# Gate and up projections by 2x2 block products in a two-layer inference step; down in four chunks

## Chip, cores and metric

One core of a Trainium2 chip runs the whole program. The metric is the device time of one execution in microseconds; lower is better.

## What is computed

One step of a small hybrid decoder: an HGRN2 layer, then a forgetting-attention layer, each followed by a dense SwiGLU block. The change lies in the two SwiGLU blocks.

```
D_MODEL = 1024; D_FF = 2816            # 576 tokens: 512 of a prompt, 64 of samples
def swiglu_ffn(x, g, w_gu, w_down):
    h = rmsnorm(x, g) @ w_gu           # w_gu: 1024 x 5632, gate and up side by side
    a, b = jnp.split(h, 2, axis=-1)
    return (jax.nn.silu(a) * b) @ w_down
...
x = x + o @ w_out                      # the "o" units below: mixer or attention output
x = x + swiglu_ffn(x, ffn_norm[layer], w_gate_up[layer], w_down[layer])
```

## The kernel before

Activations stand transposed: features on the 128 partitions, the 576 tokens (T) as columns, in two PSUM banks of 288 (HALF). Precision comes from splitting: every operand is rounded to fp32r (high) and the rest is kept as another fp32r tile (low), so that each product is three matmuls, high x high, high x low, low x high, of 128x128 weights against 288 columns, twice for the two halves. D_MODEL is KD = 8 tiles, D_FF is KF = 22.

`trunk` runs once for each layer (t0, then t1) as a list UNITS, one output tile of 128 features each: 8 "o" units, then g and u for each of 22 hidden tiles, then for each of 8 output tiles "d" and "D", the two halves of the hidden tiles. In t0 another 25 units follow (f, q, k, v: attention inputs). All engines run through the list in its order and meet by semaphores:

- SyncE (line 1844) loads a unit's weights, 512 KB, into one of two halves of the ring wraw, once GpSimd has finished with the unit two before.
- ScalarE rounds them to wh (round_weights, line 1944), two units ahead; after a gate unit it applies silu (line 1972). stream (lines 1950 to 1960) scales, rounds and squares the tiles of x after an o or D unit.
- GpSimd subtracts, wl = wraw - wh (line 2020).
- TensorE runs a unit: 8 tiles x 3 x 2 = 48 matmuls for o, g, u, and 66 for d and D (line 1901). mean (line 1881) gives the sum of squares for the norm, root takes its root on ScalarE.
- VectorE (lines 2029 to 2081) adds a finished tile to x, makes its low part, scales the gate by rstd before and after silu (lines 2062, 2066), multiplies gate by up (2076), rounds (2079) and takes the low part of the hidden tile (2081).

t1 also turns each finished tile back on TensorE (turn_out, lines 1915, 1916) and stores it.

## Time and profile before

| | us |
|---|---|
| median of 3 runs | 1867.31 |
| lowest and highest | 1866.49, 1870.87 |
| profiled execution, its span | 1864.6 |

The profile is of one execution; its page gives the span, from the first to the last instruction, as that execution's own time, and no other. Against the median of the runs the span is 2.7 us short. Engines in the rows: PE is TensorE's matmuls, PEld its weight loads, DVE is VectorE, ACT ScalarE, POOL GpSimd, SP SyncE. "L2066" is line 2066 of the kernel. A matmul row gives the latency of each (about 296 ns); their distance is what counts when many stand in a row.

### The profile page before, as it was taken

The numbers are of one execution on the slowest core, as the hardware profiler recorded it, in microseconds if no ns is written. First come the engines' busy times: TensorE is split into PE (matmuls) and PEld (weight loads), VectorE is DVE, ScalarE is ACT, GpSimd is POOL, SyncE is SP. The second block draws the span as 40 slices with busy tenths as digits, with TensorE's granted clock in tenths as the row PEclk, the third lists the DMA queues.
The fourth block names the chain that finished last, engine by engine and source line by source line (L and its number), as shares of the span: only waits on it lengthen the run. The fifth ranks groups of instructions, "written<-read, shape, count | busy, mean of one in ns | idle before, by whom it ended". The sixth has DMA issues, their size and how long they took to land. (4 is left out here: it accounts for less than half of the span.)

```text
span 1864.6 us, 41136 instructions
## 1 busy us (share of the span) xinstructions
PE 1815.1 (97%) x17185; PEld 1692.6 (91%) x17185; DVE 913.6 (49%) x1392; ACT 694.5 (37%) x1097; POOL 582.0 (31%) x298
## 2 busy tenths in 40 slices
PE   8999998999999999999998999999989999999998
PEld 7999997999999999999997677777779999999998
DVE  4757766345555521145653466655543555554000
ACT  5365455431221222245632555555544212222111
POOL 3333221243333343333531011221113333333332
PEclk9999999999999999999999999999999999999999
DMA  5333341222322232242356999999963222223222
GB/s 126 89 97 82 83 111 55 79 80 80 90 81 80 83 93 83 76 142 72 114 178 211 396 386 386 381 360 363 361 217 91 80 80 85 85 80 97 79 78 82
DMA packets 289101, 273.75 MB, mean 147 GB/s; under 512 B 19602, under 2 KB 250099, under 8 KB 288404
## 3 DMA queue, kind: packets, MB, share of 16 engines
q1 hardware_dynamic: 286980, 268.62, 44.1%
q8 instruction: 137, 2.24, 0.5%
q10 hardware_dynamic: 1792, 1.44, 0.3%
q0 software_dynamic: 144, 1.05, 0.2%
q14 instruction: 48, 0.39, 0.1%
HBM read 254.64 MB, written 16.43 MB: 145 GB/s over the span
## 5 line engine op out<-in xcount | busy, mean ns | idle before, releaser
L2020 POOL TENSOR_TENSOR a_wl<-a_wraw,a_wh 128x1024 fp32r<-128x1024 f32 (+2 forms) x91 | 233.5, 2566 | 401.1 <-ACT a_wh L1944 401.0
L2020 POOL TENSOR_TENSOR b_wl<-b_wraw,b_wh 128x1024 fp32r<-128x1024 f32 (+1 forms) x66 | 172.7, 2616 | 298.3 <-ACT b_wh L1944 298.3
L1901 PE MATMUL ps<-xh,a_wh 128*128 128x288 f32 x1104 | 238.4, 298 | 0.0
L1901 PE MATMUL ps<-xh,a_wl 128*128 128x288 f32 x1104 | 236.9, 296 | 0.0
L1901 PE MATMUL ps<-xl,a_wh 128*128 128x288 f32 x1104 | 236.8, 296 | 0.0
L1944 ACT ACTIVATE a_wh<-a_wraw 128x1024 fp32r<-128x1024 f32 (+2 forms) x91 | 100.6, 1106 | 335.5 <-PE ps L1901 315.4
L1944 ACT ACTIVATE b_wh<-b_wraw 128x1024 fp32r<-128x1024 f32 (+1 forms) x66 | 75.0, 1136 | 318.5 <-PE ps L1901 318.5
L2037 DVE TENSOR_TENSOR xT<-xT,ps 128x576 f32<-128x576 f32 x32 | 24.1, 754 | 320.8 <-PE ps L1901 320.8
L1901 PEld LDWEIGHTS ps<-xh,a_wh 128*128 128x128 f32 x1104 | 177.0, 187 | 1.1 <-issue 0.2
L1901 PEld LDWEIGHTS ps<-xh,a_wl 128*128 128x128 f32 x1104 | 177.2, 187 | 0.6
L1901 PEld LDWEIGHTS ps<-xl,a_wh 128*128 128x128 f32 x1104 | 177.2, 187 | 0.6
L1591 DVE COPY at_kt<-ps 128x512 f32<-128x512 f32 x128 | 88.5, 692 | 128.7 <-PE ps L1285 128.7
L1901 PE MATMUL ps<-xh,b_wh 128*128 128x288 f32 x704 | 151.4, 297 | 0.0
L1901 PE MATMUL ps<-xh,b_wl 128*128 128x288 f32 x704 | 151.1, 296 | 0.0
L1901 PE MATMUL ps<-xl,b_wh 128*128 128x288 f32 x704 | 150.9, 296 | 0.0
L648 POOL TENSOR_TENSOR a_wl<-a_wraw,a_wh 128x1024 fp32r<-128x1024 f32 x32 | 79.1, 2472 | 200.2 <-ACT a_wh L543 184.5
L1901 PE MATMUL ps<-f_h,b_wh 128*128 128x288 f32 x608 | 121.7, 299 | 6.3 <-DVE f_h L1744 6.3
L1901 PE MATMUL ps<-f_h,a_wh 128*128 128x288 f32 x580 | 116.1, 298 | 3.2 <-POOLq L2018 3.2
L403 PE MATMUL ps<-xh,a_wh 128*128 128x288 f32 x512 | 115.2, 304 | 0.1
L1901 PEld LDWEIGHTS ps<-xh,b_wh 128*128 128x128 f32 x704 | 113.7, 188 | 0.1
L1901 PEld LDWEIGHTS ps<-xl,b_wh 128*128 128x128 f32 x704 | 113.7, 188 | 0.0
L1901 PEld LDWEIGHTS ps<-xh,b_wl 128*128 128x128 f32 x704 | 113.7, 188 | 0.0
(352 smaller groups left out, 3880.6 us busy)
## 6 DMA issues: line engine op xcount, KB each, us to landing
a_wraw<-in_w_gate_up SPq DMA_DIRECT2D x44, 512.0 KB, 3.9
b_wraw<-in_w_gate_up SPq DMA_DIRECT2D x44, 512.0 KB, 3.8
xT<-in_cache_k SPq DMA_DIRECT2D x40, 512.0 KB, 6.4
xT<-in_cache_v SPq DMA_DIRECT2D x40, 512.0 KB, 6.9
a_wraw<-in_a_w_in SPq DMA_DIRECT2D x32, 512.0 KB, 4.2
f_h_plain<-in_cache_k SPq DMA_DIRECT2D x30, 512.0 KB, 6.1
xl_plain<-in_cache_v SPq DMA_DIRECT2D x30, 512.0 KB, 6.8
f_h_plain<-in_cache_v SPq DMA_DIRECT2D x30, 512.0 KB, 6.6
```

Of the source, the lines that this page charges most:

```text
L403: mm = pe.matmul(ps[:, zbank(n) + a, 0:HALF], wt[:, n % 2, t, :], at[:, t, a * HALF:(a + 1) * HALF], start=t == 0 and i == 0, stop=t == KD ...
L648: pool.tensor_tensor(wl[:, n % 2], wraw[:, n % 2], wh[:, n % 2].bitcast(F32), ALU.subtract).then_inc(e["low"], 1)
L1591: dve.tensor_copy(kt[:, f, :], ring_bank(x)).then_inc(copied["dve"], 1)
L1901: mm = pe.matmul(ps[0:width(n), bank(n) + a, 0:HALF], wt[:, base(n) + t, 0:width(n)], ap[:, first + t, a * HALF:(a + 1) * HALF], start=kin ...
L1944: act.activation(part(wh, n), part(wraw, n), ACT.Copy).then_inc(e["high"], 1)
L2020: pool.tensor_tensor(part(wl, n), part(wraw, n), part(wh, n).bitcast(F32), ALU.subtract).then_inc(e["low"], 1)
L2037: dve.tensor_tensor(x, x, out(n), ALU.add).then_inc(e["streamed"], 1)
```

## The change

Gate and up of one hidden tile become one unit. Weights and activations are taken as 2x2 blocks (gate or up, even or odd tile of the contraction; even or odd tile, first or second half of the tokens), and the four block products are built from seven (Strassen's method in Winograd's form). Seven weight operands: A11, A22, A12 as they are; S1 = up-even + up-odd and S3 = up-even + gate-even, made by one transfer that GpSimd issues and that adds A22 and A11 in SBUF onto two more copies of up-even (add_operands); S2 = S1 + A11 and S4 = A12 + S2 by VectorE (fold). Seven activation blocks of each pair of tiles are made while the o units run (cross, low_combinations). The results are negative throughout, which the subtraction in residual undoes.

A unit is 7 steps (pos 0 to 6) of 4 pairs x 3 = 12 matmuls. For each step ScalarE rounds the operand of 512 columns (round_part, three steps ahead), and its low part goes into one of five slots, made by VectorE for gate steps (low_part, two steps ahead) and by GpSimd for down steps (low_block). Sums that PSUM can't build are finished by three copies of ScalarE (snapshot) and two additions of VectorE (second_up, gates). The down product stays plain but runs in four chunks of 4, 6, 6 and 6 hidden tiles, each after its gate units (the first three after one more), 4 units a chunk, 4 steps a unit; a step is 12 matmuls in the first chunk and 18 after. The count of matmuls in the trunk (line 1901 before; lines 2072, 2116, 2135 now) goes from 8262 to 3696 + 2112 + 1926 = 7734.

The diff, cut to what the prediction speaks of:

```diff
+A22, A11, S1, S3, A12, S2, S4 = range(7)
+def fast_products():
+    return ((A11, 0, 0), (S1, 1, 2), (S2, 4, 0), (A12, 2, 1), (S3, 5, 0), (S4, 3, 2), (A22, 6, 0))
...
+    chunks = [(0, 4), (4, 10), (10, 16), (16, KF)]
+    C = len(chunks)
+    ROWS = KD // 2
+    UNITS = [("o", f) for f in range(KD)]
+    for c, (first, end) in enumerate(chunks):
+        UNITS += [("g", i) for i in range(first + (1 if c else 0), end)]
+        if c < C - 1:
+            UNITS += [("g", end)]
+        UNITS += [("d", c, j) for j in range(ROWS)]
...
+    BANKS = ((0, 1, 2), (3, 6, 7))
+    DOWN_BANKS = ((0, 6), (2, 2))
+    SLOTS, AHEAD, HRING = 5, 3, 8
...
+                def fetch(n):
+                    m, pairs = n - KD, pairs_of(n)
+                    if m == 0:
+                        sp.wait_ge(e["low"], KD)
+                    elif m == 1:
+                        sp.wait_ge(e["used"], KD)
+                    else:
+                        wait_low(sp, base[m - 1])
...
+                    wanted = ((A11, 0, 0), (A22, 1, 1), (S1, 1, 0), (S3, 1, 0)) if kind(n) == "g" else ((A11, 0, 0), (A12, 0, 1), (S1, 1, 0), (A22, 1, 1))
+                    for dst, a, x in wanted:
+                        sp.dma_start(operand(m, dst), block(a, x)).then_inc(fetched[m % 2], 16)
+                    if kind(n) == "g":
+                        sp.dma_start(operand(m, A12), block(0, 1)).then_inc(later[m % 2], 16)
...
+                def product(n, pos):
+                    m, pairs = n - KD, pairs_of(n)
+                    _, b, _ = PRODUCTS[pos]
+                    banks_ready(n, pos)
+                    high, low = block_ready(n, pos)
+                    for t, q in enumerate(pairs):
+                        if m == 0:
+                            pe.wait_ge(e["comblow"], combined(2 * q) + (1 if b < 2 else 2 if b >= 4 else 3))
+                        at = slice(t * P, (t + 1) * P)
+                        for i, (wt, part) in enumerate(((high, 0), (high, 1), (low, 0))):
+                            mm = pe.matmul(place(m, pos), wt[:, at], combination(2 * q, part, b), start=pos in (0, 1, 3) and t == 0 and i == 0,
+                                           stop=t == len(pairs) - 1 and i == 2, skip_group_check=True)
+                    mm.then_inc(e["multiplied"], 1)
...
+                        return
+                    m, pos = step_at[s]
+                    which = block_at(KD + m, pos)
+                    if s >= SLOTS:
+                        act.wait_ge(e["multiplied"], s - SLOTS + 1)
+                    if pos == 0:
+                        act.wait_ge(fetched[m % 2], fetches(m))
+                    if kind(KD + m) == "g":
+                        gates = gates_before(m)
+                        if which == A12:
+                            act.wait_ge(later[m % 2], 16 * gates_before(m, m % 2))
+                        if which in (S1, S3):
+                            act.wait_ge(summed_up[m % 2], 16 * gates_before(m, m % 2))
+                        if which in (S2, S4):
+                            act.wait_ge(e["folded"], 2 * gates - (1 if which == S2 else 0))
+                    act.activation(slot(s, 0), operand(m, which), ACT.Copy).then_inc(e["parthigh"], 1)
...
+                def snapshot(n, pos):
+                    m, i = n - KD, UNITS[n][1]
+                    dst = (kept[:, i % 2, 0, :], up[:, i % 2, :], kept[:, i % 2, 1, :])[pos]
+                    if i > 1:
+                        act.wait_ge(e["product"], i - 1)
+                    elif pos == 0:
+                        act.wait_ge(e["added"], KD - 1)
+                    act.wait_ge(e["multiplied"], base[m] + pos + 1)
+                    act.activation(dst, place(m, pos), ACT.Copy).then_inc(e["snapped"], 1)
...
+                    elif n in fast:
+                        for pos in range(steps(n)):
+                            if kind(n) == "g" and pos < 3:
+                                snapshot(n, pos)
+                            round_part(base[n - KD] + pos + AHEAD)
...
+                            if kind(n) == "g" and pos == 6:
+                                silu(UNITS[n][1])
...
+                def add_operands(n):
+                    if kind(n) != "g":
+                        return
+                    m = n - KD
+                    pool.wait_ge(fetched[m % 2], fetches(m))
+                    pool.dma_start(operand(m, S1, 2), operand(m, A22, 2), accum_op=ALU.add).then_inc(summed_up[m % 2], 16)
...
+                def low_part(s):
+                    if s >= STEPS or kind(KD + step_at[s][0]) == "d":
+                        return
+                    m, pos = step_at[s]
+                    dve.wait_ge(e["parthigh"], s + 1)
+                    dve.tensor_tensor(slot(s, 1), operand(m, PRODUCTS[pos][0]), slot(s, 0).bitcast(F32), ALU.subtract).then_inc(e["partlow"], 1)
+                def fold(n, which):
+                    if kind(n) != "g":
+                        return
+                    m = n - KD
+                    if which == S2:
+                        dve.wait_ge(summed_up[m % 2], 16 * gates_before(m, m % 2))
+                        if m >= 2:
+                            wait_low(dve, base[m - 1])
+                    else:
+                        dve.wait_ge(later[m % 2], 16 * gates_before(m, m % 2))
+                        dve.wait_ge(e["folded"], 2 * gates_before(m) - 1)
+                    dve.tensor_tensor(operand(m, which), operand(m, S1 if which == S2 else A12), operand(m, A11 if which == S2 else S2), ALU.add
+                                      ).then_inc(e["folded"], 1)
...
+                def second_up(n):
+                    m, i = n - KD, UNITS[n][1]
+                    dve.wait_ge(e["snapped"], snap[m, 1] + 1)
+                    dve.wait_ge(e["multiplied"], base[m] + 5)
+                    dve.tensor_tensor(up[:, i % 2, :], up[:, i % 2, :], place(m, 4), ALU.add).then_inc(e["taken"], 1)
...
+                def gates(n):
+                    m, i = n - KD, UNITS[n][1]
+                    dve.wait_ge(e["snapped"], snap[m, 2] + 1)
+                    dve.wait_ge(e["multiplied"], base[m] + 6)
+                    if i > 0:
+                        dve.wait_ge(e["scaled"], i)
+                    dve.tensor_tensor(gate, kept[:, i % 2], ps[:, BANKS[m % 2][1]:BANKS[m % 2][1] + 2, 0:HALF], ALU.add).then_inc(e["taken"], 1)
+                def gated(n):
+                    m, i = n - KD, UNITS[n][1]
+                    dve.wait_ge(e["taken"], take[m, 5] + 1)
                     if i == 0:
                         dve.wait_ge(e["rstd"], 1)
+                    dve.tensor_tensor(gate, gate, halves(rstd[:]), ALU.mult).then_inc(e["gated"], 1)
+                def scale_gate(i):
                     dve.wait_ge(e["silu"], i + 1)
+                    dve.tensor_tensor(kept[:, i % 2], gate, halves(rstd[:]), ALU.mult).then_inc(e["scaled"], 1)
+                def multiply(i, m):
+                    dst = entered(i)
                     dve.wait_ge(e["scaled"], i + 1)
+                    if i < 2:
+                        dve.wait_ge(e["comblow"], combined(KD))
                     else:
...
+                    elif n in fast:
+                        last = heads and n > TAIL - ROWS
+                        for pos in range(steps(n)):
+                            if pos == 0 and mixed(n) is not None:
+                                multiply(mixed(n), n - 1 - KD)
+                            if kind(n) == "d":
+                                for tile in range(2):
+                                    if pos == closing(n, tile):
+                                        residual(n, tile)
+                            elif pos == 4:
+                                second_up(n)
+                            elif pos == 5:
+                                gates(n)
...
+                                low(2 * UNITS[n][2] - 3 + pos)
+                            low_part(base[n - KD] + pos + 2)
+                            if pos == 1:
+                                fold(n, S4)
+                                if mixed(n) is not None:
+                                    low_hidden(mixed(n))
...
+                            if n == TAIL - 1 and pos in (1, 3):
+                                weigh(TAIL + (pos - 1) // 2)
```

How the order moves. VectorE, one hidden tile, before (t_small holds rstd, gate and product; f_h and f_l the hidden tile):

```order
L2062 TENSOR_TENSOR t_small<-ps,t_small 128x576
L2066 TENSOR_TENSOR t_small<-t_small 128x576
L2076 TENSOR_TENSOR t_small<-t_small,ps 128x576
L2079 CAST f_h<-t_small 128x576
L2081 TENSOR_TENSOR f_l<-t_small,f_h 128x576
```

The same engine now, from the end of one gate unit into the next (L2379 low_part, L2393 fold, L2458 gates, L2465 gated, L2469 scale_gate, L2479 and L2480 multiply):

```order
L2379 TENSOR_TENSOR f_l<-a_wh_plain,f_l 128x512
L2458 TENSOR_TENSOR ps<-t_small,ps 128x2x288
L2465 TENSOR_TENSOR ps<-ps,t_small 128x2x288
L2379 TENSOR_TENSOR f_l<-a_wraw,f_l 128x512
L2393 TENSOR_TENSOR a_wh_plain<-a_wraw 128x512
L2379 TENSOR_TENSOR f_l<-a_wraw,f_l 128x512
L2469 TENSOR_TENSOR t_small<-ps,t_small 128x576
L2479 TENSOR_TENSOR t_small<-t_small,ps 128x288
L2480 TENSOR_TENSOR t_small<-t_small,f_h_plain 128x288
L2379 TENSOR_TENSOR f_l<-a_wh_plain,f_l 128x512
L2379 TENSOR_TENSOR f_l<-a_wraw,f_l 128x512
L2393 TENSOR_TENSOR a_wl_plain<-a_wraw,a_wh_plain 128x512
```

Five operations became 16; two low parts and a fold of the next unit now stand between gated and scale_gate, and the low part of its third step, the first of the two L2379 rows at the end, behind multiply.

ScalarE in the gate and up units before:

```order
L1944 ACTIVATE a_wh<-a_wraw 128x1024 x2
L1972 ACTIVATE t_small<-t_small 128x576
L1944 ACTIVATE a_wh<-a_wraw 128x1024 x2
L1972 ACTIVATE t_small<-t_small 128x576
```

ScalarE now, from one silu (L2265) to the next; L2204 is round_part, L2261 snapshot, L2215 rounds the hidden tile:

```order
L2265 ACTIVATE ps<-ps 128x2x288
L2261 ACTIVATE t_small<-ps 128x288
L2204 ACTIVATE f_l<-a_wraw 128x512
L2215 ACTIVATE f_h<-t_small 128x576
L2261 ACTIVATE f_h_plain<-ps 128x288
L2204 ACTIVATE f_l<-a_wraw 128x512
L2261 ACTIVATE t_small<-ps 128x288
L2204 ACTIVATE f_l<-a_wl_plain 128x512
L2204 ACTIVATE f_l<-a_wraw 128x512
L2204 ACTIVATE f_l<-a_wh_plain 128x512 x2
L2204 ACTIVATE f_l<-a_wl_plain 128x512
```

Seven roundings and three copies stand between two silus, and the rounding right ahead of the second one is that of S2, which waits for the fold.

VectorE after the last o unit (L2401 adds to x, L2411 to L2415 are cross, L2420 low_combinations, L2431 accumulate):

```order
L2401 TENSOR_TENSOR xT<-xT,ps 128x576
L2411 TENSOR_TENSOR t_small<-t_small 128x288
L2413 SCALAR_TENSOR_TENSOR t_small<-t_small 128x288
L2415 SCALAR_TENSOR_TENSOR t_small<-t_small 128x288
L2420 TENSOR_TENSOR f_l<-t_small,f_l 128x3x288
L2420 TENSOR_TENSOR xl<-t_small,xh 128x2x288
L2431 TENSOR_TENSOR t_small<-t_small 128x576
L2379 TENSOR_TENSOR f_l<-a_wraw,f_l 128x512
L2393 TENSOR_TENSOR a_wh_plain<-a_wraw 128x512
```

The low part of step 1 of the first gate unit, the second L2379 of the list, stands behind all of this; that of step 0 went ahead of the last add.

## Rows read from the trace of the kernel before

**Rows 1.** The page: the span and each engine's busy time, its share, instructions.
```profile
span 1864.6 us, 41136 instructions
...
PE 1815.1 (97%) x17185; PEld 1692.6 (91%) x17185; DVE 913.6 (49%) x1392; ACT 694.5 (37%) x1097; POOL 582.0 (31%) x298
```

**Rows 2.** Windows, gate and up stretch: busy of PE, PEld, DVE, ACT, POOL; PEclk, DMA, GB/s.
```profile
1440.00:1700.00 260.00, 260.00 (x1952) 260.00 (x1951) 146.92 (x101) 55.37 (x62) 98.27 (x41) 1.00 0.28 82
```

**Rows 3.** The chain that ended last: start us, us, what.
```profile
1376.55 0.77 DVE f_h L1744
1377.32 0.14 issue
1377.46 57.08 PE ps L1901 x414
...
1435.79 312.78 PE ps L1901 x2346
```

**Rows 4.** Groups of VectorE by shape: busy us, mean ns | idle before and releaser.
```profile
L2066 DVE TENSOR_TENSOR small<-small 128x576 f32<-128x576 f32 x22 | 54.0, 2453 | 22.8 <-ACT small L1972 22.8
...
L2062 DVE TENSOR_TENSOR small<-ps,small 128x576 f32<-128x576 f32 x22 | 16.7, 758 | 49.3 <-PE ps L1901 45.1 <-ACT small L1968 4.2
...
L2053 DVE TENSOR_TENSOR t_small<-t_small 128x576 f32<-128x576 f32 x14 | 10.5, 752 | 0.0
...
L239 DVE TENSOR_TENSOR xl<-ps,xh 128x512 fp32r<-128x512 f32 x1 | 0.7, 690 | 2.2 <-ACT xh L181 2.2
```

**Rows 5.** Groups of ScalarE by shape.
```profile
L1944 ACT ACTIVATE b_wh<-b_wraw 128x1024 fp32r<-128x1024 f32 x50 | 52.8, 1057 | 205.3 <-PE ps L1901 205.3
...
L1972 ACT ACTIVATE small<-small 128x576 f32<-128x576 f32 x22 | 14.8, 671 | 0.0
```

**Rows 6.** Groups of GpSimd by shape.
```profile
L2020 POOL TENSOR_TENSOR b_wl<-b_wraw,b_wh 128x1024 fp32r<-128x1024 f32 x50 | 120.7, 2413 | 210.4 <-ACT b_wh L1944 210.4
...
L858 POOL DMA_INDIRECT xT<-in_cache_logf,past_pages x1 | 1.5, 1504 | 0.2 <-issue 0.2
...
L2020 POOL TENSOR_TENSOR a_wl<-a_wraw,a_wh 128x128 fp32r<-128x128 f32 x1 | 0.5, 457 | 2.6 <-ACT a_wh L1944 2.6
```

**Rows 7.** Timeline of TensorE, ScalarE and VectorE around two unit ends: start us, us, what.
```profile
1463.63 0.43 PE L1901 MATMUL ps<-xh,b_wh 128*128 128x288 f32 x2
...
1463.89 1.06 ACT L1944 ACTIVATE b_wh<-b_wraw 128x1024 fp32r<-128x1024 f32 x1 [5.34 <-PE ps L1901]
1464.85 0.67 ACT L1972 ACTIVATE small<-small 128x576 f32<-128x576 f32 x1
...
1463.83 0.76 DVE L2062 TENSOR_TENSOR small<-ps,small 128x576 f32<-128x576 f32 x1 [2.17 <-PE ps L1901]
1465.55 2.48 DVE L2066 TENSOR_TENSOR small<-small 128x576 f32<-128x576 f32 x1 [0.97 <-ACT small L1972]
1470.23 0.76 DVE L2076 TENSOR_TENSOR small<-small,ps 128x576 f32<-128x576 f32 x1 [2.19 <-PE ps L1901]
1471.13 0.46 DVE L2079 CAST f_h<-small 128x576 fp32r<-128x576 f32 x1
```

**Rows 8.** Timeline of VectorE: two independent operations in a row.
```profile
301.57 0.75 DVE L743 TENSOR_TENSOR hg_kd<-hg_keys,hg_suf 128x576 f32<-128x576 f32 x1
302.24 0.75 DVE L748 TENSOR_TENSOR hg_qd<-hg_q,hg_pre 128x576 f32<-128x576 f32 x1
```

**Rows 9.** Windows around a pause of TensorE: columns as in rows 2.
```profile
332.00:336.00 4.00, 0.85 (x10) 0.57 (x8) 1.00 (x2) 2.14 (x4) 0.09 (x1) 1.00 0.01 2
336.00:340.00 4.00, 3.98 (x19) 3.98 (x20) 0.75 (x1) 1.35 (x2) 0.11 (x1) 0.59 0.68 192
```

**Rows 10.** DMA issues: tile and source, queue, count, KB each, median us to landing.
```profile
b_wraw<-in_w_gate_up SPq DMA_DIRECT2D x44, 512.0 KB, 3.8
...
b_wraw<-in_w_down SPq DMA_DIRECT2D x16, 704.0 KB, 4.7
...
neg_decay<-pd_parts SPq DMA_DIRECT2D x2, 1024.0 KB, 7.5
```

More of the change, by code:

```diff
@@ new lines, in trunk, with own, downs @@
+    fast = list(range(KD, TAIL))
+    F = len(fast)
+    BANKS = ((0, 1, 2), (3, 6, 7))
+    DOWN_BANKS = ((0, 6), (2, 2))
+    SLOTS, AHEAD, HRING = 5, 3, 8
+    chunk_of = {i: c for c, (first, end) in enumerate(chunks) for i in range(first, end)}
+    unit_at = {u: n for n, u in enumerate(UNITS)}
+    def own(n):
+        return kind(n) == "d" and kind(n - 1) == "g" and chunk_of[UNITS[n - 1][1]] == UNITS[n][1]
+    def downs(n):
+        order = ((A11, 0, 0), (A12, 0, 1), (S1, 1, 0), (A22, 1, 1))
+        return [order[x] for x in ((0, 2, 1, 3) if own(n) else (0, 1, 2, 3))]
@@ new lines, in block_at, with steps, closing @@
+    def block_at(n, pos):
+        return PRODUCTS[pos][0] if kind(n) == "g" else downs(n)[pos][0]
+    def steps(n):
+        return len(PRODUCTS) if kind(n) == "g" else 4
+    def closing(n, tile):
+        return max(pos for pos in range(4) if downs(n)[pos][1] == tile)
+    step_at = [(n - KD, pos) for n in fast for pos in range(steps(n))]
+    STEPS = len(step_at)
+    base = [step_at.index((m, 0)) for m in range(F)] + [STEPS]
+    by_pool = [0]
+    for m, _ in step_at:
+        by_pool.append(by_pool[-1] + (kind(KD + m) == "d"))
@@ new lines, in fetches, with gates_before, place, pairs_of @@
+    def fetches(m):
+        return 16 * 4 * (m // 2 + 1)
+    def gates_before(m, parity=None):
+        return sum(kind(KD + x) == "g" and parity in (None, x % 2) for x in range(m + 1))
+    def place(m, pos):
+        return ps[:, BANKS[m % 2][PRODUCTS[pos][2]], 0:HALF]
+    def pairs_of(n):
+        if kind(n) == "g":
+            return list(range(KD // 2))
+        first, end = chunks[UNITS[n][1]]
+        return list(range(first // 2, end // 2))
+    def out_banks(n, tile):
+        return DOWN_BANKS[tile][(n - KD) % 2]
@@ new lines, in mixed @@
+    def mixed(n):
+        return UNITS[n - 1][1] if kind(n - 1) == "g" else None
+    take, snap = {}, {}
+    for n in fast:
+        m = n - KD
+        if mixed(n) is not None:
+            take[m - 1, 6] = len(take)
+        if kind(n) == "d":
+            for tile in sorted(range(2), key=lambda x: closing(n, x)):
+                take[m, closing(n, tile)] = len(take)
+            continue
+        for pos in (4, 5):
+            take[m, pos] = len(take)
+        for pos in range(3):
+            snap[m, pos] = len(snap)
@@ L1886, in unit @@
-                    if kind(n) != "D" and m >= 2:
-                        pe.wait_ge(e["freed"], m - 1)
-                    pe.wait_ge(e["low"], n + 1)
-                    high, low, first = {"o": (sh, sl, 0), "d": (k.fh, k.fl, 0), "D": (k.fh, k.fl, KW)}.get(kind(n), (k.xh, k.xl, 0))
-                    if kind(n) in "dD":
-                        pe.wait_ge(e["flow"], KW if kind(n) == "d" else KF)
-                    for t in range(begun if n == 0 else 0, depth(n)):
+                    if plain(n) >= 2:
+                        pe.wait_ge(e["freed"], plain(n) - 1)
```

449 lines of the change are left out of this document (316 added, 133 removed).

## The prediction

> **What bounds the kernel now.** I read the page's busy shares first: TensorE is busy 1815.1 of 1864.6 us [rows 1]. The windows then say where there is room at all: in 260 us of gate and up units TensorE is busy 260.00, VectorE 146.92 and GpSimd 98.27 [rows 2]. The chain that ended last is matmuls alone: 2346 of them in 312.78 us, 0.1333 us each [rows 3]. So a matmul that is left out gives back 0.1333 us, as long as nothing else comes late. What could come late is read from the durations of the helpers [rows 4 to 6] and from how they hand over [rows 7, 8].
>
> **What is removed.** A gate unit and an up unit were 48 matmuls each, 96 x 0.1333 = 12.8 us. Now a gate unit is seven products (steps) of four pairs by three, 84 matmuls, 11.2 us; a step is 1.6 us. 44 units save 12 each: 528 x 0.1333 = **-70.4 us**. The down matmuls stay 1056 a layer.
>
> **What VectorE gets.** GpSimd subtracted one low part of 1024 columns in 6.4 us; now VectorE makes a low part of 512 for each step. By [rows 4] VectorE takes 0.690 for 512 columns and 0.752 for 576, so about 0.97 ns a column and 0.47 for 288. One gate unit is seven lows (4.83), two folds (1.38), second_up (0.47), gates, gated, scale_gate and low_hidden (4 x 0.755) and two multiplies (0.94): 10.6 us of work in 11.2. The 2.45 us of line 2066 is this same kind of operation while GpSimd works, against 0.752 on its own [rows 4]; with no GpSimd subtraction in a gate unit I take the short values. That alone would still fit. It is the order that does not.
>
> **The chain between two gate units.** Time 0 is the start of the last step (pos 6) of a unit; a prime marks the next unit. Handing over costs 0.20 from the start of the next matmul to VectorE's start (1463.63 to 1463.83 [rows 7]), 0.03 between ScalarE and VectorE (silu ends at 1465.52, line 2066 starts at 1465.55), 0.04 between dependent VectorE operations (some 0.14 with one more semaphore instruction between), 0.14 from VectorE to TensorE [rows 3]. Independent operations overlap by 0.08 on VectorE [rows 8] and 0.10 on ScalarE [rows 7]. ScalarE takes 0.671 for 576 columns and 1.057 for 1024 [rows 5], so 0.62 for 512. Then:
> - gates 0.20 to 0.96, gated 1.00 to 1.75;
> - low of step 0' to 2.37. TensorE starts step 0' at 2.51; it could have at 1.60. Late by 0.91.
> - fold of S2' to 2.98; only then ScalarE rounds S2' (to 3.63), and only behind that rounding stands silu (to 4.20). VectorE makes the low of step 1' meanwhile (3.59).
> - scale_gate 4.23 to 4.99, two multiplies to 5.90, low of step 2' to 6.51. TensorE starts step 2' at 6.65; with step 0' at 2.51 it could have at 5.71. Late by 0.94.
> - steps 2' to 5' run through: the lows of 3', 4', 5' are done at about 7.1, 9.1 and 10.2, each ahead of its step, and that of 6' at 12.7. Last step at 6.65 + 6.4 = 13.05.
>
> So the period of a gate unit is 13.05 us, not 11.2, and above the 12.8 of before. The stall of 1.85 occurs wherever a gate unit follows a gate unit: 4 + 5 + 5 + 4 = 18 a layer, 36 in all, **+66.6 us**. In front of a down unit there is none: GpSimd makes those lows, 384 columns in about 1.0 us (457 ns for 128, 2.41 us for 1024 [rows 6]) under a step of 2.4 (256 columns in 0.74 under 1.6 in the first chunk). There the two-source operations of VectorE may wait for GpSimd as in line 2066, by up to 1.0 each; the hidden tile they make is wanted 6.4 us into the unit, which hides it.
>
> **Other places.**
> - First gate unit of a layer: before, a tile's low part was wanted only with its own k. Now the last o tile is followed on VectorE by add, three crossings, two low_combinations, an accumulate, and only then the low of step 1. With 0.76 + ScalarE 0.78 + three of about 0.5 + ScalarE's first rounding of 864 columns (about 0.9) + 1.06 + 0.67 + 0.67 + 0.61 and the hand-overs, that is 7.5 us, where step 0 ends at 1.6: 6 us idle. The low of step 2 comes some 0.4 late, and root and its table loads, which before had a unit to run in, push the first gated operation by about 1.4. 7.8 a layer, **+15.6**.
> - After an idle 3 us the granted clock falls: 0.59 in 336 to 340 [rows 9]. What that costs is in the chain: the 414 matmuls from 1377.46 on, after a pause of 6.3 us, take 57.08 where 0.1333 each makes 55.2 [rows 3]. +1.9 a layer, **+3.8**.
> - Down to gate: the first gate unit after a chunk is odd-numbered three times a layer, its first step writes bank 3, and that waits for the residual of the last tile: 0.20 + 0.76 + 0.14. 6 x 1.1 = **+6.6**. The subtraction of step 1 behind the residual ends at 1.6, still in time.
> - End of layer 0: last tile's low and the sum of squares now stand behind two more accumulates and a weigh; the mean matmul at t = 5 waits about 2.5. End of layer 1: one more tile to turn and store, about 0.5. **+3.0**.
> - The accumulating transfer. No row has one. It moves 512 KB. Lower bound 3.8 (512 KB, plain) + 1.5 (the GpSimd-issued indirect one) = 5.3 us; upper bound 7.5 (1 MB, for its read and write) + 1.5 = 9.0 [rows 6, 10]. I take 6.5, nearer the plain transfer, whose size it has. The unit's blocks are asked for at -0.3 of the unit two before; 512 KB take 3.8 and 704 KB 4.7 [rows 10], so 1 MB about 6.2, and the sum is wanted by the fold of S2' at 2.3 of the next unit, that is 13.05 + 2.3 = 15.4. It has about 9.4 us: nothing in the sum at either bound.
>
> The Trainium skill has a rule that speaks against a transfer issued from GpSimd beside a busy VectorE: SBUF — State Buffer, section "SBUF: two separate sides", says that VectorE operations in a two-port mode lock GpSimd out so that it cannot write the descriptors. [...]
>
> **Sum.** -70.4 + 66.6 + 15.6 + 3.8 + 6.6 + 3.0 = +25.2 on the profiled span of 1864.6. The median of the runs is 1867.3, 2.7 above that span (launch and spread), so I add to it: 1892, rounded.
>
> **Rivals.**
> 1. *The chain is shorter than its rows.* gates, gated and silu now write PSUM, of which the trace has no row; I took the SBUF forms (0.755, 0.755, 0.671, and 0.755 for scale_gate). Against it: line 2062 with its PSUM source costs the same as the SBUF form. For it: nothing but the missing row. The change breaks even where the stall is (70.4 - 29.0) / 36 = 1.15 us. If these four took 0.45 each, 1.1 us less in all, the stall would be 0.75 and the time 1892 - 36 x 1.1 = 1852: faster. 12%.
> 2. *The accumulating transfer bounds.* From 9.4 us on each microsecond lengthens every gate-to-gate period. At 12 us: 36 x 2.6 = +94, 1986; at 10.5, 1932. 10%.
> 3. *The clock falls in the gate runs.* Each period has two pauses of 0.9 us. Rows show the fall only after 3 us and more [rows 3, 9], and the stretches around them full. If each period lost the 1.9 us of such a fall: 36 x 1.9 = +68, 1960. 5%. The Trainium skill, TensorE: Matmul & The Clock Gate, section "A second HAM failure mode: psum-queue depth-cycling", tells of just that, short pauses between groups with the clock going up and down; no row before has it.
> 4. *The change does not do what it says, or matmuls cost otherwise.* The instruction count falls by 528, so the first is out. Twelve in a row into one bank, where before two banks alternated have no row. At a pitch of 0.140, 3696 x 0.007, some of it in the stall: +20. 3%.
>
> **How the numbers follow.** Forecast 70%: 1892, its own range 1872 to 1915 (each link of the chain known to 0.03, eleven links, times 36; the first gate unit to 2 us). The range takes in half of rival 1 below and the mild ends of 2 and 3 above: 1850 to 1945. A measurement of this kernel tells 0.3%, 5.6 us, from no change. Faster: rival 1 and a tail of the forecast, 0.15. Same 0.07. Slower 0.78.
>
> **What would show it.** Right: TensorE waits for the low parts on VectorE (line 2379) about 72 times for 0.9 us, some 66 us, and twice for 6; gate units every 13.0 us; silu starting behind a rounding that waits for a fold; the time from issue to landing of the sums under 9 us; the clock at 1.00 in the gate runs. Wrong: gate units every 11.2 to 11.6 us (rival 1), TensorE or VectorE waiting on DMA (rival 2), a granted clock below 0.9 in a gate run (rival 3), a pitch other than 0.133 (rival 4).

## The result, and the profile after it

The changed kernel takes 1916.62 us (median of 4 runs, 1912.14 to 1920.5), the kernel before on the same chip 1866.9: a ratio of 1.0263, 95% interval 1.0245 to 1.0282. That is 49.7 us slower. The profiled execution has a span of 1914.6, 50.0 above that of before. The forecast was 25 us slower, 1892. The direction is the forecast's, but half of the loss was not in the sum: the time lies 1.6 us above the forecast's own range (1872 to 1915) and inside the wide one (1850 to 1945). The part above 1915 was drawn for two rivals, the transfer and the clock. What filled it is neither, so it is in part luck that the range holds the time.

The page of the changed kernel, the lines that answer to [rows 1]:

```profile
span 1914.6 us, 42094 instructions
PE 1772.5 (93%) x16657; PEld 1629.2 (85%) x16657; DVE 1104.0 (58%) x1964; ACT 884.3 (46%) x1613; POOL 431.9 (23%) x350
```

VectorE has 190 us more and ScalarE as much, GpSimd 150 less, as the moves of the low parts say. TensorE's busy time is no measure of what the matmuls saved: a matmul behind which nothing follows at once is counted with its tail. The window over two gate units (168 matmuls, 22.4 us at 0.1333) shows 23.30, at a granted clock of 1.00, where [rows 2] had a TensorE with no idle time at all:

```profile
1583.90:1610.10 26.20, 23.30 (x168) 22.45 (x168) 19.41 (x33) 12.34 (x25) 1.34 (x3) 1.00 0.58 141
```

What TensorE waited for in the changed kernel (engine, line, what it waited for: us in all, times, the longest):

```profile
PE ps L2116 <- DVE f_l L2379: 56.0, 72, 2.1
PE ps L2116 <- issue: 14.0, 4, 5.6
PE ps L2116 <- DVE xT L2444: 5.6, 6, 1.0
PE ps L2072 <- POOL a_wl L2359: 4.9, 5, 1.8
PE ps L2072 <- POOL b_wl L2359: 4.8, 5, 1.6
PE ps L2052 <- issue: 4.7, 1, 4.7
```

The first line is the stall between gate units, the second the first gate unit of each layer, the third the step from down to gate. The fourth and fifth are news: o units (line 2072) wait for GpSimd's low part of their weights. The last is the mean at the end of layer 0.

**One gate-to-gate handover** in the timeline of the changed kernel (start us, us, engine, line). TensorE's line 2116 starts pos 6 of the unit before at 1590.35, step 0' at 1592.91 and step 2' at 1597.03.

```profile
1590.35 1.76 PE L2116 MATMUL ps<-f_l 128*128 128x288 f32 x12
1590.61 0.76 DVE L2458 TENSOR_TENSOR ps<-small,ps 128x576 f32<-128x576 f32 x1 [0.52 <-issue]
1591.41 0.77 DVE L2465 TENSOR_TENSOR ps<-ps,small 128x576 f32<-128x576 f32 x1
1592.08 0.68 DVE L2379 TENSOR_TENSOR f_l<-b_wh_plain,f_l 128x512 fp32r<-128x512 f32 x1
1592.68 0.68 DVE L2393 TENSOR_TENSOR b_wl_plain<-b_wh_plain 128x512 f32<-128x512 f32 x1
1592.91 0.37 PE L2116 MATMUL ps<-xh,f_l 128*128 128x288 f32 x1 [0.80 <-DVE f_l L2379]
1593.46 0.63 ACT L2204 ACTIVATE f_l<-b_wl_plain 128x512 fp32r<-128x512 f32 x1 [5.07 <-DVE b_wl_plain L2393]
1594.00 0.63 ACT L2265 ACTIVATE ps<-ps 128x576 f32<-128x576 f32 x1
1594.66 0.76 DVE L2469 TENSOR_TENSOR small<-ps,small 128x576 f32<-128x576 f32 x1 [0.69 <-ACT ps L2265]
1596.19 1.29 DVE L2379 TENSOR_TENSOR f_l<-b_wl_plain,f_l 128x512 fp32r<-128x512 f32 x2
1597.03 0.64 PE L2116 MATMUL ps<-f_l 128*128 128x288 f32 x3 [0.66 <-DVE f_l L2379]
```

Measured from 1590.35, step 0' starts at 2.56 (forecast 2.51), ScalarE's rounding of S2' ends at 3.74 (3.63), silu at 4.28 (4.20), scale_gate at 5.07 (4.99), and step 2' starts at 6.68 (6.65). In the chain that ended last the pattern comes back every 13.12 us (1583.90, 1597.03, 1610.14); the forecast was 13.05. The 0.07 between them: the chain is 0.03 longer, beginning with a handover to VectorE of 0.26 instead of 0.20, and the four steps from step 2' to the next pos 6 take 6.44 (1597.03 to 1603.47) instead of 6.40.

**Where the 50 us lie.** The starts that cut the span into stretches: first o matmul of layer 0, first f matmul behind layer 0's down units (16 wide), first o matmul of layer 1. After:

```profile
337.78 0.79 PE L2072 MATMUL ps<-f_h,a_wh 128*128 128x288 f32 x4 [3.18 <-POOLq L2357]
392.56 0.37 PE L2116 MATMUL ps<-xh,f_l 128*128 128x288 f32 x1 [1.46 <-issue]
828.10 0.42 PE L2072 MATMUL ps<-xh,a_wh 128*16 128x288 f32 x2
1406.44 0.82 PE L2072 MATMUL ps<-f_h,b_wh 128*128 128x288 f32 x2 [6.90 <-DVE f_h L1749]
1467.26 0.37 PE L2116 MATMUL ps<-xh,f_l 128*128 128x288 f32 x1 [1.47 <-issue]
```

Before (1377.46 is in [rows 3]; the first gate matmuls are the third and fourth of these lines):

```profile
336.02 0.66 PE L1901 MATMUL ps<-f_h,a_wh 128*128 128x288 f32 x3 [3.17 <-POOLq L2018]
806.79 0.42 PE L1901 MATMUL ps<-xh,a_wh 128*16 128x288 f32 x2
383.22 0.43 PE L1901 MATMUL ps<-xh,a_wh 128*128 128x288 f32 x2
1430.38 0.42 PE L1901 MATMUL ps<-xh,b_wh 128*128 128x288 f32 x2
```

| stretch | before | after | difference | forecast |
|---|---|---|---|---|
| ahead of the first o unit | 336.0 | 337.8 | +1.8 | 0 |
| o units, layer 0 (to the first gate matmul) | 47.2 | 54.8 | +7.6 | 0 |
| gate, up and down, layer 0 (to the first f matmul) | 423.6 | 435.5 | +12.0 | +11.1 |
| f unit and layer 1's mixer (to its first o matmul) | 570.7 | 578.3 | +7.7 | +2.5 |
| o units, layer 1 | 52.9 | 60.8 | +7.9 | 0 |
| gate, up and down, layer 1 (to the end) | 434.2 | 447.3 | +13.1 | +11.6 |

The forecast column splits the terms of the sum in two halves, with the mean's 2.5 in the fourth row. The stretches that the prediction worked out step by step (third and last) come out 0.9 and 1.5 us from it. The rest of the miss is in the o units, 15.5 us, and around the f unit, 5.

**The o units.** One of them in the timeline of the changed kernel, layer 0:

```profile
361.56 0.75 DVE L2401 TENSOR_TENSOR xT<-xT,ps 128x576 f32<-128x576 f32 x1 [2.05 <-PE ps L2072]
...
364.63 0.93 ACT L2209 ACTIVATE f_l<-t_small 128x864 fp32r<-128x864 f32 x1 [0.93 <-DVE t_small L2415]
366.04 1.04 ACT L2185 ACTIVATE a_wh<-a_wraw 128x1024 fp32r<-128x1024 f32 x1
367.15 2.40 POOL L2359 TENSOR_TENSOR a_wl<-a_wraw,a_wh 128x1024 fp32r<-128x1024 f32 x1 [5.40 <-ACT a_wh L2185]
367.23 2.93 DVE L2431 TENSOR_TENSOR t_small<-t_small 128x576 f32<-128x576 f32 x1
369.70 0.77 PE L2072 MATMUL ps<-f_h,a_wh 128*128 128x288 f32 x4 [1.18 <-POOL a_wl L2359]
```

Read it backwards: TensorE waits 1.18 for GpSimd, GpSimd idles 5.40 for ScalarE's rounding of the weights (line 2185), and that stands in ScalarE's queue behind the rounding of the combinations, which waits for VectorE's three crossings. From the residual's addition (361.56) to the weights' low part (369.55) it is 8.0 us, where a unit of TensorE lasts 6.4.

**The end of layer 0** in the changed kernel:

```profile
832.95 2.37 POOL L2359 TENSOR_TENSOR a_wl<-a_wraw,a_wh 128x1024 fp32r<-128x1024 f32 x1 [6.42 <-ACT a_wh L2185]
833.04 3.75 DVE L2431 TENSOR_TENSOR t_small<-t_small 128x576 f32<-128x576 f32 x2
836.90 2.23 PE L2052 MATMUL ps<-t_small,mean 128*128 128x288 f32 x4 [4.66 <-issue]
```

The two additions that the mean waits for (line 2431) are the last in VectorE's queue; they take 3.75 us for two instead of 1.5, beside GpSimd's 2.37. The weighting of the q weights (1.22) and two low parts (1.42) stand ahead of them from 830.57 on.

### The profile page after: what moved, and what is told of

Same layout as the page of the kernel before. It is cut to its first block and busy times, and to the rows that moved or that the text cites. A ratio compares the mean times of both kernels' runs of the same rounds, so it can differ in the third digit from the quotient of the medians.

```text
span 1914.6 us, 42094 instructions
## 1 busy us (share of the span) xinstructions
PE 1772.5 (93%) x16657; PEld 1629.2 (85%) x16657; DVE 1104.0 (58%) x1964; ACT 884.3 (46%) x1613; POOL 431.9 (23%) x350
## 5 line engine op out<-in xcount | busy, mean ns | idle before, releaser
L2116 PE MATMUL ps<-xh,f_l 128*128 128x288 f32 x1408 | 308.7, 300 | 48.5 <-DVE f_l L2379 28.9
L2116 PEld LDWEIGHTS ps<-xh,f_l 128*128 128x128 f32 x1408 | 234.8, 190 | 58.0 <-issue 51.1
L2135 PE MATMUL ps<-f_h,f_l 128*128 128x288 f32 x2112 | 284.0, 296 | 0.0
L2135 PEld LDWEIGHTS ps<-f_h,f_l 128*128 128x128 f32 x2112 | 282.1, 189 | 0.0
L2116 PE MATMUL ps<-f_l 128*128 128x288 f32 x1584 | 236.2, 298 | 27.2 <-DVE f_l L2379 27.2
L2116 PEld LDWEIGHTS ps<-f_l 128*128 128x128 f32 x1584 | 217.8, 189 | 35.8 <-issue 35.6
L2116 PE MATMUL ps<-xl,f_l 128*128 128x288 f32 x704 | 208.9, 297 | 0.0
L2116 PEld LDWEIGHTS ps<-xl,f_l 128*128 128x128 f32 x704 | 133.7, 190 | 0.0
L408 PE MATMUL ps<-xh,a_wh 128*128 128x288 f32 x512 | 116.0, 306 | 0.0
L408 PE MATMUL ps<-xh,a_wl 128*128 128x288 f32 x512 | 112.3, 298 | 0.0
L1453 ACT ACTIVATE at_kt<-ps 128x512 f32<-128x512 f32 x128 | 75.6, 594 | 60.8 <-PE ps L1290 56.6
L2204 ACT ACTIVATE f_l<-b_wh_plain 128x512 fp32r<-128x512 f32 (+2 forms) x79 | 46.3, 586 | 85.4 <-DVE b_wh_plain L2393 46.8
L2204 ACT ACTIVATE f_l<-a_wh_plain 128x512 fp32r<-128x512 f32 (+2 forms) x79 | 46.3, 586 | 84.7 <-DVE a_wh_plain L2393 46.1
```

Of the source, the lines that this page charges most:

```text
L408: mm = pe.matmul(ps[:, zbank(n) + a, 0:HALF], wt[:, n % 2, t, :], at[:, t, a * HALF:(a + 1) * HALF], start=t == 0 and i == 0, stop=t == KD ...
L1453: act.activation(kt[:, f, :], ring_bank(x), ACT.Copy).then_inc(copied["act"], 1)
L2116: mm = pe.matmul(place(m, pos), wt[:, at], combination(2 * q, part, b), start=pos in (0, 1, 3) and t == 0 and i == 0, stop=t == len(pairs) ...
L2135: mm = pe.matmul(ps[:, first + a, 0:HALF], wt[:, at], hidden(i, part)[:, a * HALF:(a + 1) * HALF], start=opens and t == 0 and y == 0, stop ...
L2204: act.activation(slot(s, 0), operand(m, which), ACT.Copy).then_inc(e["parthigh"], 1)
```

## The experiments

Every kernel is timed beside the kernel before on the same chip, and what an edit is worth is told as the difference of two excesses over that chip's own median of before (1866.9, 1867.15, 1867.39 and 1865.65 in the four groups of runs); the changed kernel's excess is 49.7 us, its ratio 1.0263. By the widths of the intervals (0.0016 to 0.003 to either side) such a difference is known to some 4 us, so small ones rest on the trace.

### ScalarE's order at the last step

```diff
-                            round_part(base[n - KD] + pos + AHEAD)
+                            if kind(n) == "g" and pos == 6:
+                                silu(UNITS[n][1])
+                            round_part(base[n - KD] + pos + AHEAD)
```

(the later call of silu goes)

> ScalarE's silu stands ahead of the rounding of the next unit's S2 instead of behind it; nothing else changes. Order theory (the period between two gate units is a chain of queued operations): scale_gate then waits only for VectorE's own queue and starts 0.78 us earlier, the period of a gate unit goes from 13.12 to about 12.35 us, 36 x 0.78 = 28 us less than the changed kernel, about 1889. Throughput theory (VectorE's 10.6 us of work a unit sets the period): no change, 1916. Transfer theory (the accumulating transfer comes last): no change.

Measured: 1884.04 us, ratio 1.0083 (1.0066 to 1.0101), an excess of 16.9: 32.8 less, where 28 were expected. The waits for line 2379 are half as many, only those ahead of step 0' are left, and the period is 12.33 (step 0' at 1573.10, 1585.43, 1597.76):

```profile
PE ps L2116 <- DVE f_l L2379: 28.8, 36, 0.8
```

One line of order, with no work added or taken away, is worth two thirds of the loss. The stall ahead of step 2' is the rounding that stands ahead of silu. The longest wait fell from 2.1 to 0.8: the extra 1.4 us behind the first gate unit of each layer, which the expectation left out, is gone with it.

### VectorE's order at the last step but one

```diff
                            elif pos == 5:
+                                low_part(base[n - KD] + pos + 2)
                                 gates(n)
                                 gated(n)
```

(low_part behind it is left out at pos 5)

> VectorE makes the low part of the next unit's step 0 ahead of gates and gated instead of behind them. Order theory: step 0 starts without a stall (0.9 us a unit gone), everything behind it is 0.6 us earlier, period 12.5, 36 x 0.6 = 22 us less, about 1895. Throughput theory: no change, since VectorE does the same work. Transfer theory: no change.

Measured: 1895.62 us, ratio 1.0157 (1.014 to 1.0174), 21.2 less. Again 36 waits are left, now ahead of step 2', and each is longer (1.14 in a gate run), since silu's chain starts a low part later: 43.5 us in 36 waits.

### A low part doubled, off the chain and on it

VectorE makes one low part of each gate unit twice: that of step 4, for which it has time, or that of step 0.

```diff
+                    if pos == 4:
+                        dve.tensor_tensor(slot(s, 1), operand(m, PRODUCTS[pos][0]), ...).then_inc(e["twice"], 1)
+                        dve.wait_ge(e["twice"], gates_before(m))
```

> VectorE makes the low part of step 4 of each gate unit twice (0.7 us more work in each of 44 units), where by the trace it idles 1.5 us soon after. Order theory: no change, within 3 us of 1916. Throughput theory: 36 to 44 x 0.73 = 26 to 32 us more, about 1945. Transfer theory: no change.

> VectorE makes the low part of step 0 of each gate unit twice, the same 0.7 us, but between gated and the fold. Order theory: 36 x 0.73 = 26 us more, about 1943. Throughput theory: the same 26 to 32 us as for step 4. Transfer theory: no change.

Measured: off the chain 1915.37 us, ratio 1.0249 (1.023 to 1.0267), no change. On it (`pos == 0`) 1947.53, 1.0432 (1.0415 to 1.045), 31 more. The same 0.7 us of work, 44 times:

```profile
PE ps L2116 <- DVE f_l L2382: 55.5, 72, 2.1
```
```profile
PE ps L2116 <- DVE f_l L2382: 82.1, 72, 2.1
```

So the kernel is not bound by how much VectorE does in a gate unit (10.6 of 13.1 us) but by what stands in the chain from the last product but one to step 2', the 6.7 us of the timeline above.

### The o units: ScalarE's rounding of the weights, two places

```diff
                    square(f)
+                   if f + 2 < KD:
+                       round_weights(f + 2)
                    round_combinations(f)
```

> In the o units ScalarE rounds the weights of the unit after next ahead of the rounding of the activation combinations, instead of behind it; nothing else changes. Theory that the late o units are late because those weights stand behind the crossings: the 7 to 8 us that the o stage lost in each layer come back, about 14 us less than the changed kernel, 1902. Rival, that GpSimd and VectorE hold each other up there: the subtractions still take their time, no more than 4 us back.

Measured: 1908.88 us, ratio 1.0236 (1.021 to 1.0262), 8.2 less, where 14 were expected. Every second o unit was still 1.1 us late for GpSimd. So the rounding went to the front of the unit, ahead of the residual's stream, too:

```diff
                     if kind(n) == "o":
+                        if n + 2 < KD:
+                            round_weights(n + 2)
                         stream(n)
-                        if n + 2 < KD:
-                            round_weights(n + 2)
```

> The o units once more, one edit on the changed kernel: ScalarE rounds the weights of unit n+2 at the very front of unit n, ahead of the residual's stream and of the combinations. With the rounding behind the stream and ahead of the combinations the kernel gained 7.7 us and every second o unit was still about 1.1 us late. Theory 'ScalarE's place in the queue': the stream waits for VectorE's addition (0.76 us) and takes 0.78 and 0.67 us, so another 2.2 us are won for each set of weights and every pause between o units goes: 12 to 15 us under the changed kernel's 1916.6, at 1902 to 1905. Rival 'GpSimd and VectorE slow each other': the weights' low part is late because its 2.4 us are stretched by VectorE's work at the same time, and the place in the queue no longer matters: no more than 8 to 9 us under, at 1908.

Measured: 1900.54 us, ratio 1.0183 (1.0166 to 1.02): 14.8 us less, as much as the o units had lost. In layer 0 the waits between o units are gone and the stretch from the first o matmul (336.86) to the first gate matmul (384.60) is 47.7, where it had been 54.8 and before the change 47.2:

```profile
336.86 0.80 PE L2072 MATMUL ps<-f_h,a_wh 128*128 128x288 f32 x4 [3.16 <-POOLq L2357]
384.60 0.37 PE L2116 MATMUL ps<-xh,f_l 128*128 128x288 f32 x1 [0.38 <-issue]
```

GpSimd's own operation still takes 2.4 or 3.0 us there, so the rival, that contention sets it, falls: it has slack as soon as it starts in time.

### The end of layer 0: the additions first

```diff
                             for f in (KD - 2, KD - 1):
-                                low(f)
+                                accumulate(KD + f)
+                            weigh(TAIL + 1)
                             for f in (KD - 2, KD - 1):
-                                accumulate(KD + f)
+                                low(f)
```

(weigh(TAIL + 1) at pos 3 goes)

> The end of layer 0 alone, one edit on the changed kernel: behind the last down unit VectorE takes its two additions to the sum of squares first, then the weighting of the next q unit's weights, then the two low parts; before it was weighting, low parts, additions, and the last two additions took 3.75 us beside GpSimd's rounding, and TensorE stood 4.66 us before the mean. Theory 'the order of VectorE's queue': the sum of squares is complete some 3.5 to 4.5 us earlier; the low parts then end where the sum ended, since step 6 of the unit needs them, so TensorE waits there instead, for 1.5 to 2.5 us in all: 2 to 3 us under 1916.6, at about 1914. Rival 'contention': whatever stands last takes 3.75 us beside GpSimd, and nothing is won: within 1 us of 1916.6.

Measured: 1909.57 us, ratio 1.023 (1.0212 to 1.0247): 5.8 us less, twice what was expected. The wait ahead of the mean is 0.24 instead of 4.66, and the next one 1.15, for the q weights:

```profile
827.85 3.34 DVE L2431 TENSOR_TENSOR t_small<-t_small 128x576 f32<-128x576 f32 x4
831.29 1.21 PE L2052 MATMUL ps<-t_small,mean 128*128 128x288 f32 x4 [0.24 <-issue]
```

Four additions in 3.34 us, since GpSimd is idle then; the wait that I had expected for the low parts did not come. The expectation had carried no price for the contention, and the pause that is gone also takes a stretch of slow matmuls with it (the mean's 2.23 us are 1.21).

### The first gate unit: what its pause hangs on

VectorE's queue was the prediction's reason. The first test made the sums land later: two accumulating transfers of 256 KB, the second issued when the first has landed.

```diff
-                    pool.dma_start(operand(m, S1, 2), operand(m, A22, 2), accum_op=ALU.add).then_inc(summed_up[m % 2], 16)
+                    pool.dma_start(operand(m, S1), operand(m, A22), accum_op=ALU.add).then_inc(half_sum[m % 2], 16)
+                    pool.wait_ge(half_sum[m % 2], 16 * gates_before(m, m % 2))
+                    pool.dma_start(operand(m, S3), operand(m, A11), accum_op=ALU.add).then_inc(summed_up[m % 2], 16)
```

> The two weight sums by two accumulating transfers of 256 KB, the second issued when the first has landed, so that the sums come some 3 to 4 us later than the 4.5 us after issue of now. Order theory: they are wanted 4 us later than they land, so no change, within 4 us of 1916. Transfer theory: each period grows by the delay, 36 x 3 = 100 us and more.

Measured: 1929.42 us, ratio 1.0323 (1.0294 to 1.0352), 12.3 more. The gate runs are as they were (56.1 us in 72 waits for the low parts), so there the sums do have slack. But the pause behind the first step grew from 5.5 to 8.0 us in layer 0 and from 5.6 to 7.7 in layer 1, and one down unit in each layer waited, 2.9 and 2.3 us, for a low part of GpSimd, whose queue now holds a wait for the first sum:

```profile
PE ps L2117 <- issue: 18.9, 4, 8.0
PE ps L2136 <- POOL f_l L2341: 5.2, 2, 2.9
```

In the changed kernel's timeline of that pause VectorE's queue and the sum end within 0.3 us of each other: VectorE is through its additions at 398.80 and then waits 0.33 for ScalarE, whose rounding of S1 had waited for the transfer.

```profile
391.40 1.02 POOL L2333 DMA_DIRECT2D a_wraw<-a_wraw  x1 [7.06 <-DMA a_wraw<-in_w_gate_up]
398.05 0.75 DVE L2431 TENSOR_TENSOR t_small<-t_small 128x576 f32<-128x576 f32 x1
398.46 0.63 ACT L2204 ACTIVATE f_l<-a_wraw 128x512 fp32r<-128x512 f32 x1 [1.52 <-DMA a_wraw<-a_wraw]
399.12 0.69 DVE L2379 TENSOR_TENSOR f_l<-a_wraw,f_l 128x512 fp32r<-128x512 f32 x1 [0.33 <-ACT f_l L2204]
399.92 0.58 PE L2116 MATMUL ps<-xh,f_l 128*128 128x288 f32 x1 [5.53 <-issue]
```

The sum was issued at 391.40 and landed at 398.43: 7.0 us, not the median's 4.6, beside the fetch of the next unit, issued from 391.14 on. So two limits stand at one place, and taking one away shows little. The kernel that took VectorE's away is the second one of the next section (pauses 4.75 and 5.48); this one, built on it, moves the transfer too. No run moved the transfer alone. The first unit's blocks that lie in the buffer of o unit 6 are fetched as soon as that is read, and only S1 and S3 wait for the last buffer:

```diff
                     if m == 0:
-                        sp.wait_ge(e["low"], KD)
+                        sp.wait_ge(e["low"], KD - 1)
...
                     for dst, a, x in wanted:
+                        if m == 0 and dst == S1:
+                            sp.wait_ge(e["low"], KD)
                         sp.dma_start(operand(m, dst), block(a, x)).then_inc(fetched[m % 2], 16)
```

(and m == 0 fetches A12 ahead of the four)

> The pause behind the first step of the first gate unit, one edit on the kernel that had the three moves, the o unit's move and step 1 ahead of the combinations (1840.8 us, pauses 4.75 and 5.48). The fetch of the first unit goes in two parts: the two blocks and A12 that lie in the buffer of the last o unit but one are fetched as soon as that buffer is read, only the two blocks that receive the sums wait for the last o unit's. Theory 'the pause is the chain fetch, accumulating transfer, rounding': the fetch took 6.3 us (378.89 to 385.2), the accumulating transfer 6.3 more (385.56 to 391.84); with two blocks to fetch instead of five behind the last buffer the sum is issued about 2 us earlier and runs clear of the next unit's fetch, which starts at 385.66: the sum lands at 388 to 389 instead of 391.84, the pauses shrink to 1 to 2 us, 5 to 8 us under, at 1833 to 1836. Rival 'VectorE's queue' (as the prediction had it): the pause stays, within 2 us of 1840.8.

Measured: 1834.17 us, ratio 0.9833 (0.9814 to 0.9853), against 0.9867 without the split: 4.9 us less. In layer 0 the sum is issued at 383.98 and landed at 389.18, in 5.2 us; the pause is 1.93 where it had been 4.75:

```profile
389.20 0.63 ACT L2208 ACTIVATE f_l<-a_wraw 128x512 fp32r<-128x512 f32 x1 [0.35 <-DMA a_wraw<-a_wraw]
```

In layer 1 the expectation of 1 to 2 us missed: the pause fell only from 5.48 to 4.24. The sum is issued at 1419.20 there and ScalarE's rounding starts behind it at 1425.12, 5.9 us later.

### The versions that beat the kernel before

The two moves in the gate runs together, and with them the low part of step 2' ahead of scale_gate:

> The two moves together (silu first; low part of step 0 ahead of gates) and a third: the low part of the next unit's step 2 ahead of scale_gate. Order theory: both stalls go, the period falls from 13.12 to 11.2 to 11.6 us, 36 x 1.5 to 1.9 = 54 to 68 us less than the changed kernel, 1848 to 1862, under the kernel before. Throughput theory, now that no order hides it: VectorE has 10.6 us of work in 11.2 and cannot keep up with the hand-overs, period 12 or more, 1876 or more.

Measured: 1844.84 us, ratio 0.9893 (0.9868 to 0.9917), 1.1% under the kernel before and 72.3 us less than the changed kernel, somewhat more than the 54 to 68 expected. No wait for VectorE's low parts is left, and in 260 us of layer 0, gate and down units together, TensorE is busy 257.14 of them (windows, columns as in [rows 2]), with VectorE at 59%:

```profile
440.00:700.00 260.00, 257.14 (x1917) 255.09 (x1917) 153.26 (x245) 108.15 (x215) 57.75 (x62) 1.00 0.52 132
```

In a run of six gate units alone (1626.59 to 1694.61) VectorE is busy 54.47 of 68.02 us, 80%, and TensorE 68.00. In the changed kernel's window above VectorE was at 74% and TensorE waited.

With the first of the two edits in the o units, and in the first gate unit the rounding and the low part of step 1, and the fold of S2, ahead of the low parts of the combinations:

> The three moves, the weights first in the o units, and in front of the first gate unit the low part of step 1 ahead of the low parts of the combinations. If the terms add up: the time of the three moves, less 14 for the o units, less about 8 for the first gate unit (a pause of 5.5 us a layer becomes 2 to 3, and the fall of the clock after it goes): 1826 to 1840. If the stalls only move on to the next wait, it stays above 1850.

Measured: 1840.77 us, ratio 0.9867 (0.9844 to 0.9889), 4.1 less than with the three moves alone, where 14 and about 8 had been priced: the expectation missed. The first pauses stayed at 4.75 and 5.48: with VectorE's queue out of the way, ScalarE's rounding waited 3.17 for the transfer. The fetch in two parts, above, was tried for that reason.

> All edits together: the three moves in the gate runs, the weights at the front of the o units, step 1 ahead of the combinations, the first unit's fetch in two parts, and the end of layer 0 with the additions first. If the parts add up as priced one by one: 1840.8 less 5 to 8 (the fetch in two parts), less 4 to 7 (the rest of the o units' pauses), less 2 to 3 (end of layer 0): 1823 to 1830. If the pauses behind one another only move (o units end earlier, the first fetch does not start earlier with them), 1833 to 1836.

Measured: 1816.93 us, ratio 0.9734 (0.9718 to 0.9751) to the kernel before, 2.7% faster. Against the kernel with the fetch in two parts that is 17.2 less, where the weights at the front (14.8 less 8.2) and the end of layer 0 (5.8) had been worth 12.4 alone; the 5 between them are no more than such sums are known to. It is also under the 1823 to 1830 expected. The pause of 4.24 in layer 1 is gone with these edits: it is 1.73 in either layer. What is left of TensorE's waits in the gate and down units:

```profile
PE ps L2120 <- DVE xT L2450: 5.6, 6, 1.0
PE ps L2120 <- issue: 4.2, 4, 1.7
PE ps L2120 <- ACT small L2267: 1.7, 1, 1.7
PE ps L2120 <- ACT t_small L2267: 1.7, 1, 1.7
```

So of the 70.4 us that the fewer matmuls save, 48.7 arrive once the queues are in another order. The four lines above and a wait of 1.1 for the q weights behind layer 0 make 14 of the other 22; the last two are for ScalarE's copies of results (snapshot) in the first gate unit of each layer, which come late there. A gate unit with no stall takes 11.25 us (1622.72 to 1633.97) instead of 11.20, 2 more in 44 units. The rest was not assigned.

## Why the prediction came out as it did

- **Matmuls, -70.4: held.** The pitch is 0.133 in the gate runs too (36 matmuls from 1585.57 to 1590.35, 4.78 us), 12 in a row into one bank included; rival 4 is out.
- **Gate to gate, +66.6: held**, each link to about 0.1 us; the period was 13.12, not 13.05, and the waits came 72 times. Their sum reads 56.0 and not some 66, since the idle time ahead of a matmul leaves out the tail of the one before (two waits of 0.80 and 0.66 make 1.92 of the period). Both moves of order and the doubled low part show that it is the order and not the load. Rival 1 is out: with a PSUM target gates takes 0.76, gated 0.77 and silu 0.63, where the SBUF forms take 0.755, 0.755 and 0.67; the rival needed 0.45.
- **First gate unit, +15.6: the size held, the reason was half of it.** 5.53 and 5.57 us of idle time against 6, and 1.4 at the next unit as forecast. But the prediction gave the sum slack everywhere ("nothing in the sum at either bound"), and here the transfer, begun late, ends with VectorE's queue. With the queue out of the way the transfer alone still holds TensorE 4.75 and 5.48 us; that the queue alone would too is read from the trace, where it ends 0.33 earlier, and no run shows it.
- **The clock, +3.8: held within what the rows can tell.** Behind the first pause the next 12 matmuls take 3.02 us (399.92 to 402.94) instead of 1.6, at a granted clock of 0.50, and the 12 behind them 1.82: 1.6 in layer 0, and 1.8 in layer 1 (24 matmuls from 1474.67 to 1479.71), against 1.9. In the gate runs it stays at 1.00, so rival 3 is out: the rule on short pauses in the Trainium skill, TensorE: Matmul & The Clock Gate, section "A second HAM failure mode: psum-queue depth-cycling", did not come to bear at two pauses of 0.80 and 0.66 us in 13.
- **Down to gate, +6.6: held**, 6 waits of 0.9, 5.6 in all.
- **End of layer 0, +2.5 of the 3.0: mis-sized.** The wait was 4.66, and undoing its order gave 6 us back. The step that failed is the duration of the two additions: they were put at the short value, while [rows 4] had the same form of operation at 2.45 beside a working GpSimd, and at this place GpSimd works.
- **The o units: the step that is missing.** The prediction follows the last o tile and asks what comes late behind it, but not what the new work does to the units that it runs beside. What stands behind an added wait was asked of VectorE in the gate units, not of ScalarE in the o units, where the rounding of weights stands behind combinations that wait for VectorE. That is 15.5 us, the largest part of the miss, and the second of the two experiments there gives back 14.8.
- **The accumulating transfer, 0: held in the gate runs, and its bounds did not.** 512 KB land 4.6 us after the issue, below the lower bound of 5.3, which had added GpSimd's whole 1.5 of an indirect issue; a plain one takes it 0.86. Beside a VectorE that is 74% busy (19.41 of 26.20) no stretching shows in that median. The Trainium skill, SBUF — State Buffer, section "SBUF: two separate sides", tells of a lock-out of GpSimd under VectorE's operations in a two-port mode; beside the two-source additions and subtractions of this kernel the median shows none. Rival 2 is out for the gate runs.

The 1.8 us ahead of the first o unit are no loss of the change. None of the edits touches the code there, and in the traces of these kernels the first o matmul starts anywhere from 332.88 (the three moves) to 337.78 (the changed kernel). Around layer 1's mixer 1.5 us stay open: with the additions first that stretch is 572.2 (826.91 to 1399.08) against 570.7 before, and between kernels whose edits do not touch it it goes from 577.7 to 580.1.

## What to carry to other kernels

When an edit adds a hand-over between two engines, write down each engine's queue for every stage that runs beside it, and ask of each instruction behind the new wait who needs it: here a stage that the edit was not about lost 15 us that way, and one moved call gave it back. An engine's busy share does not say whether it binds: VectorE held TensorE up at 74% of a gate run and did not at 80%. Whether it does is told by the order in the few microseconds between the last input and the first consumer, and doubling a piece of work on and off that stretch shows it cheaply. Where two limits end within 0.3 us, remove both before saying that either is harmless.

## What the hardware showed beside this

- An SBUF-to-SBUF accumulating transfer issued by GpSimd, from the issues of the changed kernel and of the one with two transfers (KB each, median us to landing). These two show that half the size saves 1.3 of 4.6 us:

```profile
a_wraw<-a_wraw POOLq DMA_DIRECT2D x11, 512.0 KB, 4.6
```
```profile
a_wraw<-a_wraw POOLq DMA_DIRECT2D x22, 256.0 KB, 3.3
```

- Beside a GpSimd subtraction single operations of VectorE are stretched: one addition of 576 columns took 2.93 us beside a subtraction of 2.40, where it takes 0.75 alone, and two took 3.75. GpSimd's own operation takes 2.4 to 3.0 us. An operation on whose end something hangs should not stand beside it.
